# Stick-breaking attention beside HGRN2 on one core: the first key's score row copied by VectorE behind its softplus, in place of ScalarE between exponential and logarithm

## The chip, the core and the metric

The kernel runs on one core of one Trainium2 chip. The time is that of one execution on the device, in microseconds (us), as the median over runs. The engines are named as in the profile: PE (TensorE; PEld is its weight load), ACT (ScalarE), DVE (VectorE), POOL (GpSimd), SP (SyncE). Each works through a queue of its own in order, and engines wait for each other by semaphores.

## What is computed

One step of a layer with two parallel branches, over 1024 new frames and 8 running streams of 16 frames. The part that matters is the attention of the 1024 frames, with 8 heads of 64:

```python
def stick_breaking_block(q, k, v, q_pos, k_pos):
    z = jnp.einsum('bthd,bshd->bhts', q, k) * (SB_HEAD_DIM ** -0.5)
    mask = k_pos[None, :] < q_pos[:, None]
    log_fail = jnp.where(mask, jax.nn.log_sigmoid(-z), 0.0)
    after = lax.cumsum(log_fail, axis=3, reverse=True) - log_fail
    a = jnp.where(mask, jnp.exp(jax.nn.log_sigmoid(z) + after), 0.0)
    return jnp.einsum('bhts,bshd->bthd', a, v)
```

So the weight of a key is the exponential of its score, less the sum of softplus(score) over itself and all later keys. The other branch (a linear recurrence), the input projections, the gates, the output projection and the norms fill the rest.

## The kernel before

Projections are products of float32 matrices split into a high and a low part, three matmuls for each block (line 671, 384 columns each). The program goes over four pairs of heads. A pair has an attention stage (`B_STEPS`, 27 steps), in which the projections for the recurrence are put between the attention's matmuls on PE as filler, and a recurrence stage, in which those for the next pair's attention are.

An attention step n (of 24) handles one tile of 128 keys by up to 512 queries for one head. Scores stand with keys on partitions and queries on columns. Steps go from the last keys to the first: steps 0 to 7 are queries 0 to 511, steps 8 to 23 queries 512 to 1023, two heads in turn. Tiles on the diagonal (steps 0 to 7 and 8 to 15) are narrower for the late keys: 128, 256, 384, then 512 columns. The sum over later keys is carried from tile to tile by one row: the log weight of the tile's first key (partition 0), less its raw score, is what the next tile of that head has to add. That is why the raw score row must be saved before PE adds to it in place.

The instructions of a step, by tile name and line:

- PE, lines 794 and 795: scores of step n into one of four banks `ZB`. It waits for the weights and for `later_row` of step n-4.
- ACT, 1293: `E` = exp(scores). 1296: copy of the first key's score row into `zr` (steps with keys left below: 0 to 5 and 8 to 21). 1298: logarithm of 1 + `E`, which waits for the exponential.
- DVE, 1676: softplus, the larger of `E` (capped) and the score; 1680: on diagonal tiles a product with the causal mask.
- ACT, 1306: weights `Aw` of step n-2; 1310: `SPH`, the rounded high part of the softplus (but for a head's first tile).
- DVE, 1517: `later_row` of step n-2, `zr` = log weight - `zr`, on one partition. 1688: `SPL`, the low part of the softplus of step n.
- ACT, 1315: `RT`, the high part of `later_row`, which waits for 1517. Then the recurrence's elementwise work and the emptying of filler products, and the next step's exponential.
- DVE, 1523: the low part of `RT`. Then scans for the recurrence (1719), copies (1463) and splits of weights (1450, 1455).
- PE, 808: the sums for step n-2, in `ZB` in place: over `SPH`, `RT` and `SPL`, or over `E` for a head's first tile.

All order is that of the program text: each engine's queue is written out by hand, and nothing schedules it again.

Of the kernel before, what the change touches and what calls it, by code (L numbers as in the profile page):

```python
# [226 lines left out]
def build(nc, xT, wch, ckT, cv, st, c1, c2, yT, okT, ov, osp, oss, spill):  # L227
    with ExitStack() as ctx:
# [197 lines left out]
        s_sp1 = sem("softplus_raw")  # L426
        s_sp = sem("softplus")
        s_S = sem("later_row")
        s_rz = sem("later_rows_zeroed")
        s_sph = sem("softplus_high")  # L430
        s_spl = sem("softplus_low")
# [223 lines left out]
        def _(pe):  # L655
# [115 lines left out]
            for p in range(PAIRS):  # L771
# [5 lines left out]
                for n in range(B_STEPS):  # L777
                    if n < NS:
                        wd, j, h = STEPS[n]
                        c0, t = first_col(n), NS * p + n  # L780
                        if n == 0:
                            pe.wait_ge(s_qkh, 6 * (p + 1))
                            pe.wait_ge(s_qkl, 6 * (p + 1))
                        if n == 3:
                            need(pe, s_kn, NT * p)
                            need(pe, s_knl, p)
                            need(pe, s_hl, 3 * p)
                        need(pe, s_a, t - 3)
                        if n >= 4:
                            need(pe, s_S, SUMS * p + sums_until(n - 4))  # L790

                        c0 = row_col(n)
                        keys, queries = slice(j * P, (j + 1) * P), slice(wd * QW + c0, (wd + 1) * QW)
                        nc.tensor.matmul(ZB[n % 4][:, c0:QW], KS[h][:, keys], QS[h][:, queries], start=True, stop=False)  # L794
                        nc.tensor.matmul(ZB[n % 4][:, c0:QW], KS[h][:, keys], QL[h][:, queries],
                                         start=False, stop=True).then_inc(s_qk, 1)
                    mid = len(B_PIECES[n]) // 2
                    for x in B_PIECES[n][:mid]:
                        product(4 + 8 * p + x // 9, x // 3 % 3, x % 3)
                    if 2 <= n <= NS + 1:  # L800


                        m = n - 2
                        wd, j, h = STEPS[m]
                        c0, t, q = first_col(m), NS * p + m, tile_rank(m)

                        def add(weights, rows, lo):
                            return nc.tensor.matmul(ZB[m % 4][:, lo:QW], weights, rows[:, lo:QW], start=False, stop=True,  # L808
                                                    skip_group_check=True)

                        if q == 0:
                            pe.wait_ge(s_cr, 3)
                            pe.wait_ge(s_sp, t + 1)
                            i = add(negtri, E[m % 2], c0)
                        else:
                            pe.wait_ge(s_sph, SPLITS * p + rows_until(m))
                            add(negtri_r[:, :], SPH[m % 2], c0)
                            pe.wait_ge(s_Sl, SUMS * p + sums_until(m - 2))
                            add(rows_r[:, :], RT[h], row_col(m - 2))
                            pe.wait_ge(s_spl, SPLITS * p + rows_until(m))  # L820
                            i = add(negtri_r[:, :], SPL[m % 2], c0)
                        i.then_inc(s_cum, 1)
                    for x in B_PIECES[n][mid:]:
                        product(4 + 8 * p + x // 9, x // 3 % 3, x % 3)
                    if n >= 4 and n % 2 == 0:
                        wd, j, _ = STEPS[n - 4]
                        c0 = first_col(n - 4)
                        if n == 4:
                            need(pe, s_oc, 3 * p)
                            pe.wait_ge(s_te, 6 * p + 3)  # L830
                        if j == 4 * wd + 3:
                            need(pe, s_gA, 2 * p + wd)
                        pe.wait_ge(s_a, NS * p + n - 2)
                        if diagonal(n - 3):
                            pe.wait_ge(s_am, DIAGS * p + diagonals_until(n - 3))
                        for h in range(2):
                            r = slice(DH * h, DH * h + DH)
                            nc.tensor.matmul(OB[r, c0:QW], v_nat[:, j * P + DH * h:j * P + DH * h + DH],  # L838
                                             Aw[(n - 4 + h) % 3][:, c0:QW], start=(j == 4 * wd + 3), stop=(j == 0),
                                             skip_group_check=True).then_inc(s_av, 1)  # L840
                    for w12 in ended(B_PIECES[n - 2]) if n >= 2 else ():
                        turn_recurrence(p, w12)
# [199 lines left out]
        def _(act):  # L1042
# [239 lines left out]
            for p in range(PAIRS):  # L1282

                recurrence_over(act, p - 1, norm=False)
                for n in range(B_STEPS):
                    if n < NS:
                        c0, t = first_col(n), NS * p + n
                        act.wait_ge(s_qk, t + 1)
                        if n >= 2 and tile_rank(n - 2) == 0:
                            act.wait_ge(s_cum, t - 1)  # L1290
                        elif n >= 2:
                            act.wait_ge(s_spl, SPLITS * p + rows_until(n - 2))
                        nc.scalar.activation(E[n % 2][:, c0:QW], ZB[n % 4][:, c0:QW], ACT.Exp).then_inc(s_E, 1)  # L1293
                        if STEPS[n][1] > 0:
                            need(act, s_Sl, SUMS * p + (sums_until(n - 4) if n >= 4 else 0))
                            nc.scalar.activation(zr[n % 4][0:1, row_col(n):QW], ZB[n % 4][0:1, row_col(n):QW], ACT.Copy)
                        act.wait_ge(s_E, t + 1)
                        nc.scalar.activation(E[n % 2][:, c0:QW], E[n % 2][:, c0:QW], ACT.Ln, bias=1.0).then_inc(s_L, 1)  # L1298
                    if 2 <= n <= NS + 1:
                        m = n - 2  # L1300
                        c0, t = first_col(m), NS * p + m
                        act.wait_ge(s_cum, t + 1)
                        need(act, s_av, t - 2)
                        if m < 2:
                            need(act, s_hg, 3 * p)
                        nc.scalar.activation(Aw[m % 3][:, c0:QW], ZB[m % 4][:, c0:QW], ACT.Exp).then_inc(s_a, 1)  # L1306
                    if n < NS and tile_rank(n) > 0:
                        c0, t = first_col(n), NS * p + n
                        act.wait_ge(s_sp, t + 1)
                        nc.scalar.activation(SPH[n % 2][:, c0:QW], E[n % 2][:, c0:QW], ACT.Copy).then_inc(s_sph, 1)  # L1310
                    if 2 <= n <= NS + 1 and STEPS[n - 2][1] > 0:
                        m, cols = n - 2, slice(row_col(n - 2), QW)
                        act.wait_ge(s_rz, 2 * (p + 1))
                        act.wait_ge(s_S, SUMS * p + sums_until(m))
                        nc.scalar.activation(RT[STEPS[m][2]][0:1, cols], zr[m % 4][0:1, cols], ACT.Copy).then_inc(s_Sh, 1)
                    recurrence_aside(p, n)
                    for w12 in ended(B_PIECES[n]):
                        window_recurrence(p, w12)
# [118 lines left out]
        def _(dve):  # L1437
# [74 lines left out]
            def later_row(p, m):  # L1512

                cols = slice(row_col(m), QW)
                row = zr[m % 4][0:1, cols]
                dve.wait_ge(s_a, NS * p + m + 1)
                V.tensor_tensor(row, ZB[m % 4][0:1, cols], row, ALU.subtract).then_inc(s_S, 1)

            def later_row_low(p, m):
# [144 lines left out]
            for p in range(PAIRS):  # L1664
# [5 lines left out]
                for n in range(B_STEPS):  # L1670
                    if n < NS:

                        c0, t = first_col(n), NS * p + n
                        h, q, e = STEPS[n][2], tile_rank(n), E[n % 2]
                        dve.wait_ge(s_L, t + 1)
                        i = V.scalar_tensor_tensor(e[:, c0:QW], e[:, c0:QW], 88.0, ZB[n % 4][:, c0:QW], ALU.min, ALU.max)  # L1676
                        if diagonal(n):
                            i.then_inc(s_sp1, 1)
                            dve.wait_ge(s_sp1, DIAGS * p + diagonals_until(n))
                            V.tensor_tensor(e[:, c0:c0 + P], e[:, c0:c0 + P], causal, ALU.mult).then_inc(s_sp, 1)  # L1680
                        else:
                            i.then_inc(s_sp, 1)
                    if 2 <= n <= NS + 1 and STEPS[n - 2][1] > 0:
                        later_row(p, n - 2)
                    if n < NS and q > 0:
# [385 lines left out]
```

## Time and profile before

| | |
|---|---|
| median of 3 runs | 1090.89 us (1090.44 to 1092.22) |
| profiled execution | 1091.26 us, span of its instructions 1089.4 us |
| busy in the span | PE 1064.0 us, PEld 974.8, DVE 650.7, ACT 571.7, POOL 133.6 |
| granted TensorE clock | 0.995 of full speed |
| attention stages | four, some 84 us each; recurrence stages four, some 78 us |

Busy time is the union of an engine's instructions. A matmul's end is modelled, so PE's busy time includes the tails of a pipeline, and short waits can hide in it. The time of a run is a little longer than the span, since it has the launch too. Which engine sets the pace of a stretch is read from the waits in it, not from the busy shares.

### The profile page before, as it was taken

What the parts mean: (1) busy time and instruction counts of PE and PEld (TensorE: products, weight loads), DVE (VectorE), ACT (ScalarE), POOL (GpSimd) and SP (SyncE); (2) the same over time, 40 slices, a digit from 0 to 9 for tenths busy, and PEclk for the clock granted to TensorE, in tenths of its full rate; (3) what the DMA queues carried; (4) which work ended last, traced back from release to release, by engine and by line L of the source; (5) the groups of instructions that cost most, each with busy time, mean ns of one, the idle gap of its engine ahead of it and who ended that gap; (6) DMA issues with size and microseconds to landing.
All of it is one profiled execution on the core that took longest, in us unless ns stands there. A gap on an engine that the chain in (4) does not pass through costs nothing.

```text
span 1089.4 us, 16617 instructions
## 1 busy us (share of the span) xinstructions
PE 1064.0 (98%) x6260; PEld 974.8 (89%) x6260; DVE 650.7 (60%) x1139; ACT 571.7 (52%) x1264; POOL 133.6 (12%) x145
## 2 busy tenths in 40 slices
PE   8999999999999999999999999999999999999995
PEld 5998779998779998779998779999999999999994
DVE  6677798387798377797387797335522231362117
ACT  4557884467883467883567884554022123252221
POOL 0001102011112011012011012001200110121220
PEclk9999999999999999999999999999999999999997
DMA  8041032132031132031142140153111111111144
GB/s 295 1 130 49 20 109 63 57 97 96 20 127 50 62 96 86 23 136 40 61 112 70 39 135 24 40 187 109 39 39 39 40 45 52 39 40 40 39 193 174
DMA packets 41487, 84.86 MB, mean 78 GB/s; under 512 B 2112, under 2 KB 22208, under 8 KB 41280
## 3 DMA queue, kind: packets, MB, share of 16 engines
q1 hardware_dynamic: 40832, 81.43, 22.9%
q10 hardware_dynamic: 576, 2.36, 0.6%
q8 instruction: 51, 0.84, 0.3%
q14 instruction: 28, 0.23, 0.1%
HBM read 67.27 MB, written 16.52 MB: 77 GB/s over the span
## 4 chain that ended last, share of the span: by engine, by line
PE 78%; ACT 9%; DVE 9%; issue 3%; DMA 1%; ACTq 0%; POOL 0%; DVEq 0%; SPq 0%; POOLq 0%
PE bank L671 50%; PE bank L1012 9%; DVE E L1676 3%; PE bank L808 3%; ACT E L1298 2%; ACT SPH L1310 2%; PE bank L838 2%; ACT E L1293 2%; DVE E L1680 1%; PE bank L794 1%; PE bank L681 1%; PE bank L708 1%; PE bank L912 1%; PE bank L954 1%; PE bank L976 1%
## 5 line engine op out<-in xcount | busy, mean ns | idle before, releaser
L671 PE MATMUL bank<-xh,wh 128*128 128x384 f32 x1296 | 438.8, 339 | 3.1 <-issue 2.8
L671 PE MATMUL bank<-xh,wl 128*128 128x384 f32 x1296 | 439.8, 339 | 0.0
L671 PE MATMUL bank<-xl,wh 128*128 128x384 f32 x1296 | 439.2, 339 | 0.0
L671 PEld LDWEIGHTS bank<-xh,wh 128*128 128x128 f32 x1296 | 243.6, 188 | 11.2 <-issue 9.3
L671 PEld LDWEIGHTS bank<-xh,wl 128*128 128x128 f32 x1296 | 243.6, 188 | 4.5 <-issue 2.0
L671 PEld LDWEIGHTS bank<-xl,wh 128*128 128x128 f32 x1296 | 243.5, 188 | 3.2 <-issue 0.2
L1183 ACT ACTIVATE slot<-bank,ngate 128x384 f32<-128x384 f32 x48 | 27.7, 576 | 177.9 <-PE bank L671 175.3
L1450 DVE CAST wh<-wr 128x1024 fp32r<-128x1024 f32 x64 | 43.7, 683 | 99.0 <-PE bank L671 98.1
L1455 DVE TENSOR_TENSOR wl<-wr,wh 128x1024 fp32r<-128x1024 f32 x64 | 90.8, 1419 | 1.9
L1676 DVE SCALAR_TENSOR_TENSOR E<-E,bank 128x512 f32<-128x512 f32 (+3 forms) x96 | 53.1, 553 | 47.7 <-ACT E L1298 47.6
L1858 DVE TENSOR_TENSOR slot<-bank,slot 128x384 f32<-128x384 f32 x24 | 13.4, 556 | 96.6 <-PE bank L1012 96.6
L1310 ACT ACTIVATE SPH<-E 128x512 fp32r<-128x512 f32 (+2 forms) x80 | 45.4, 567 | 48.6 <-DVE E L1680 35.3
L1959 POOL TENSOR_TENSOR slot<-slot,slot 128x384 f32<-128x384 f32 x24 | 32.7, 1363 | 285.6 <-DVE slot L1859 285.4
L1012 PE MATMUL bank<-gh,wl 128*128 128x384 f32 x192 | 65.0, 339 | 0.0
L1012 PE MATMUL bank<-gh,wh 128*128 128x384 f32 x192 | 65.0, 339 | 0.0
L1012 PE MATMUL bank<-gl,wh 128*128 128x384 f32 x192 | 65.0, 339 | 0.0
L1688 DVE TENSOR_TENSOR SPL<-E,SPH 128x512 fp32r<-128x512 f32 (+2 forms) x80 | 49.0, 612 | 14.0 <-ACT SPH L1310 10.5
L1936 POOL TENSOR_TENSOR Aw<-Aw,k 128x128 f32<-128x128 f32 x64 | 30.0, 468 | 185.7 <-ACT Aw L1306 185.7
L1293 ACT ACTIVATE E<-bank 128x512 f32<-128x512 f32 (+3 forms) x96 | 44.9, 468 | 9.5 <-PE bank L808 7.9
L1298 ACT ACTIVATE E<-E 128x512 f32<-128x512 f32 (+3 forms) x96 | 48.9, 510 | 0.5
L1910 POOL TENSOR_TENSOR zA<-zA,tmpT 128x384 f32<-128x384 f32 x12 | 15.5, 1292 | 253.8 <-ACT tmpT L1078 253.8
L1428 ACT ACTIVATE ysq<-bank 128x384 f32<-128x384 f32 x21 | 10.3, 490 | 68.5 <-PE bank L671 68.5
(226 smaller groups left out, 1687.0 us busy)
## 6 DMA issues: line engine op xcount, KB each, us to landing
wr<-wch SPq DMA_DIRECT2D x64, 512.0 KB, 3.6
KTc<-ckT SPq DMA_DIRECT2D x4, 2048.0 KB, 9.6
Vc<-cv SPq DMA_DIRECT2D x4, 2048.0 KB, 8.3
graw<-gated SPq DMA_DIRECT2D x8, 576.0 KB, 7.7
xres<-xT SPq DMA_DIRECT2D x1, 4608.0 KB, 15.7
yT<-yb SPq DMA_DIRECT2D x6, 576.0 KB, 3.0
xw<-xT SPq DMA_DIRECT2D x4, 768.0 KB, 11.6
okT<-kT ACTq DMA_DIRECT2D x4, 576.0 KB, 3.0
```

The source lines that it names most:

```text
L671: i = nc.tensor.matmul(CH[n % 2][:, 0:WIN], weights[:, k, :], rows[:, k, w * WIN:(w + 1) * WIN], start=(m == 0), stop=(m == 23))
L808: return nc.tensor.matmul(ZB[m % 4][:, lo:QW], weights, rows[:, lo:QW], start=False, stop=True, skip_group_check=True)
L1012: i = nc.tensor.matmul(bk[:, 0:WIN], weights[:, t, :], rows[:, ROW_OF[t], w * WIN:(w + 1) * WIN], start=(m == 0), stop=(m == 11))
L1293: nc.scalar.activation(E[n % 2][:, c0:QW], ZB[n % 4][:, c0:QW], ACT.Exp).then_inc(s_E, 1)
L1298: nc.scalar.activation(E[n % 2][:, c0:QW], E[n % 2][:, c0:QW], ACT.Ln, bias=1.0).then_inc(s_L, 1)
L1310: nc.scalar.activation(SPH[n % 2][:, c0:QW], E[n % 2][:, c0:QW], ACT.Copy).then_inc(s_sph, 1)
L1450: V.tensor_copy(high_of(g)[:, :, :], raw_of(g)[:, :, :]).then_inc(s_whi, 1)
L1455: V.tensor_tensor(low_of(g)[:, :, :], raw_of(g)[:, :, :], high_of(g)[:, :, :].bitcast(F32), ALU.subtract).then_inc(s_wlo, 1)
L1676: i = V.scalar_tensor_tensor(e[:, c0:QW], e[:, c0:QW], 88.0, ZB[n % 4][:, c0:QW], ALU.min, ALU.max)
L1688: V.tensor_tensor(SPL[n % 2][:, c0:QW], e[:, c0:QW], SPH[n % 2][:, c0:QW].bitcast(F32), ALU.subtract).then_inc(s_spl, 1)
L1936: G.tensor_tensor(Aw[m % 3][:, c0:c0 + P], Aw[m % 3][:, c0:c0 + P], causal, ALU.mult).then_inc(s_am, 1)
L1959: G.tensor_tensor(slots[dm][:, cols], slots[dm][:, cols], slots[GATE_B_SLOT[dm]][:, cols], ALU.add).then_inc(s_mg, 1)
```

## The change

The ACT copy at line 1296 is removed, with its wait for the low part of `RT` of step n-4. A DVE copy of the same row is put behind the softplus (and its mask product) of the step, ahead of `later_row` of step n-2. It raises a new semaphore, `s_zr`. PE waits for it before the first sum that changes the bank, and `later_row` waits for its own row's copy.

```diff
@@ -426,6 +426,7 @@
         s_S = sem("later_row")
+        s_zr = sem("first_key_row_copied")
         s_rz = sem("later_rows_zeroed")
@@ -811,9 +812,11 @@
                         if q == 0:
                             pe.wait_ge(s_cr, 3)
                             pe.wait_ge(s_sp, t + 1)
+                            pe.wait_ge(s_zr, SUMS * p + sums_until(m))
                             i = add(negtri, E[m % 2], c0)
                         else:
                             pe.wait_ge(s_sph, SPLITS * p + rows_until(m))
+                            pe.wait_ge(s_zr, SUMS * p + sums_until(m))
                             add(negtri_r[:, :], SPH[m % 2], c0)
@@ -1291,9 +1294,6 @@
                         nc.scalar.activation(E[n % 2][:, c0:QW], ZB[n % 4][:, c0:QW], ACT.Exp).then_inc(s_E, 1)
-                        if STEPS[n][1] > 0:
-                            need(act, s_Sl, SUMS * p + (sums_until(n - 4) if n >= 4 else 0))
-                            nc.scalar.activation(zr[n % 4][0:1, row_col(n):QW], ZB[n % 4][0:1, row_col(n):QW], ACT.Copy)
                         act.wait_ge(s_E, t + 1)
@@ -1514,6 +1514,7 @@
                 dve.wait_ge(s_a, NS * p + m + 1)
+                dve.wait_ge(s_zr, SUMS * p + sums_until(m))
                 V.tensor_tensor(row, ZB[m % 4][0:1, cols], row, ALU.subtract).then_inc(s_S, 1)
@@ -1680,6 +1681,8 @@
                         else:
                             i.then_inc(s_sp, 1)
+                    if n < NS and STEPS[n][1] > 0:
+                        V.tensor_copy(zr[n % 4][0:1, row_col(n):QW], ZB[n % 4][0:1, row_col(n):QW]).then_inc(s_zr, 1)
                     if 2 <= n <= NS + 1 and STEPS[n - 2][1] > 0:
                         later_row(p, n - 2)
```

ACT's queue in step 17 of the first pair, before. `E_111` is the step's tile, `zr_119` its row, `zr_121` the row of step 15; the names in brackets are the semaphores that an instruction waits for:

```order
L1293 ACTIVATE E_111<-bank 128x512 [waits softplus_low,scores]
L1296 ACTIVATE zr_119<-bank 1x512 [waits later_row_low]
L1298 ACTIVATE E_111<-E_111 128x512 [waits scores_exp]
L1306 ACTIVATE Aw_122<-bank 128x512 [waits values_added,log_weights]
L1310 ACTIVATE SPH_113<-E_111 128x512 [waits softplus]
L1315 ACTIVATE RT_117<-zr_121 1x512 [waits later_row,later_rows_zeroed]
```

The same place now:

```order
L1296 ACTIVATE E_111<-bank 128x512 [waits softplus_low,scores]
L1298 ACTIVATE E_111<-E_111 128x512 [waits scores_exp]
L1306 ACTIVATE Aw_122<-bank 128x512 [waits values_added,log_weights]
L1310 ACTIVATE SPH_113<-E_111 128x512 [waits softplus]
L1315 ACTIVATE RT_117<-zr_121 1x512 [waits later_row,later_rows_zeroed]
```

The row copy between exponential and logarithm is gone; the rest keeps its order.

DVE's queue in step 17, before, from the softplus to the scan:

```order
L1676 SCALAR_TENSOR_TENSOR E_111<-E_111,bank 128x512 [waits scores_log]
L1517 TENSOR_TENSOR zr_121<-bank,zr_121 1x512 [waits weights]
L1688 TENSOR_TENSOR SPL_115<-E_111,SPH_113 128x512 [waits softplus_high]
L1523 TENSOR_TENSOR RT_117<-zr_121,RT_117 1x512 [waits later_row_high]
L1719 SCALAR_TENSOR_TENSOR lf<-k_96,lf 128x128 [waits forget_log]
```

And now:

```order
L1677 SCALAR_TENSOR_TENSOR E_111<-E_111,bank 128x512 [waits scores_log]
L1685 COPY zr_119<-bank 1x512
L1518 TENSOR_TENSOR zr_121<-bank,zr_121 1x512 [waits first_key_row_copied,weights]
L1691 TENSOR_TENSOR SPL_115<-E_111,SPH_113 128x512 [waits softplus_high]
L1524 TENSOR_TENSOR RT_117<-zr_121,RT_117 1x512 [waits later_row_high]
L1722 SCALAR_TENSOR_TENSOR lf<-k_96,lf 128x128 [waits forget_log]
```

The copy has come in between the softplus and `later_row` of the step before last, without a wait of its own.

## Rows read from the trace of the kernel before

**Rows 1.** The page's part 4: the chain that ended last, by engine and line.

```profile
PE 78%; ACT 9%; DVE 9%; issue 3%; DMA 1%; ACTq 0%; POOL 0%; DVEq 0%; SPq 0%; POOLq 0%
```

**Rows 2.** Table of stretches: the second pair's attention stage (length, busy us, instructions).

```profile
242.00:326.00 84.00, 82.12 (x444) 65.78 (x442) 67.69 (x138) 68.54 (x158) 10.54 (x19) 1.00 0.27 84
```

**Rows 3.** Timeline of ACT in step 17 (start, duration, instruction, idle time before it).

```profile
290.61 0.57 ACT L1293 ACTIVATE E<-bank 128x512 f32<-128x512 f32 x1
291.09 0.57 ACT L1296 ACTIVATE zr<-bank 1x512 f32<-1x512 f32 x1
291.57 0.61 ACT L1298 ACTIVATE E<-E 128x512 f32<-128x512 f32 x1
...
292.94 0.63 ACT L1310 ACTIVATE SPH<-E 128x512 fp32r<-128x512 f32 x1 [0.28 <-DVE E L1676]
293.59 0.63 ACT L1315 ACTIVATE RT<-zr 1x512 fp32r<-1x512 f32 x1
...
294.54 0.57 ACT L1293 ACTIVATE E<-bank 128x512 f32<-128x512 f32 x1
```

**Rows 4.** Timeline of DVE in step 17.

```profile
292.22 0.69 DVE L1676 SCALAR_TENSOR_TENSOR E<-E,bank 128x512 f32<-128x512 f32 x1 [0.55 <-ACT E L1298]
292.82 0.67 DVE L1517 TENSOR_TENSOR zr<-bank,zr 1x512 f32<-1x512 f32 x1
293.60 0.69 DVE L1688 TENSOR_TENSOR SPL<-E,SPH 128x512 fp32r<-128x512 f32 x1
```

**Rows 5.** Timeline of ACT in step 22, which has no row copy.

```profile
310.17 0.57 ACT L1293 ACTIVATE E<-bank 128x512 f32<-128x512 f32 x1
310.77 0.63 ACT L1298 ACTIVATE E<-E 128x512 f32<-128x512 f32 x1
```

**Rows 6.** Timeline of ACT in step 5 (384 columns) and step 10 (256).

```profile
250.96 0.47 ACT L1293 ACTIVATE E<-bank 128x384 f32<-128x384 f32 x1
...
251.70 0.51 ACT L1298 ACTIVATE E<-E 128x384 f32<-128x384 f32 x1
...
264.52 0.38 ACT L1293 ACTIVATE E<-bank 128x256 f32<-128x256 f32 x1 [0.60 <-PE bank L808]
...
265.06 0.40 ACT L1298 ACTIVATE E<-E 128x256 f32<-128x256 f32 x1
```

**Rows 7.** Groups by form, DVE's copies out of PSUM (busy us, mean ns | idle).

```profile
L1463 DVE COPY i_nat<-bank 128x384 f32<-128x384 f32 x12 | 6.4, 531 | 0.0
...
L1777 DVE COPY Os<-bank 128x256 f32<-128x256 f32 x4 | 1.7, 414 | 0.0
...
L1805 DVE COPY St<-bank 128x128 f32<-128x128 f32 x4 | 1.2, 292 | 5.3 <-PE bank L927 5.3
```

**Rows 8.** Timeline of all engines in step 14.

```profile
280.36 0.54 DVE L1517 TENSOR_TENSOR zr<-bank,zr 1x384 f32<-1x384 f32 x1
280.47 0.63 ACT L1310 ACTIVATE SPH<-E 128x512 fp32r<-128x512 f32 x1 [0.72 <-DVE E L1680]
281.01 0.51 ACT L1315 ACTIVATE RT<-zr 1x384 fp32r<-1x384 f32 x1
...
281.05 0.47 PE L794 MATMUL bank<-QS,KS 128*128 128x512 f32 x1 [0.37 <-DVE zr L1517]
```

**Rows 9.** Timelines: PE's step 18 score product, and DVE and PE around 300 us.

```profile
289.25 0.47 PE L794 MATMUL bank<-QS,KS 128*128 128x512 f32 x1 [0.33 <-DVE zr L1517]
...
299.30 0.53 DVE L1463 COPY i_nat<-bank 128x384 f32<-128x384 f32 x1
299.75 1.22 DVE L1455 TENSOR_TENSOR wl<-wr,wh 128x1024 fp32r<-128x1024 f32 x1
...
301.07 0.41 PE L671 MATMUL bank<-xh,wh 128*128 128x384 f32 x1 [0.71 <-issue]
```

**Rows 10.** Timelines: DVE in step 20, PE in step 22.

```profile
304.99 0.67 DVE L1517 TENSOR_TENSOR zr<-bank,zr 1x512 f32<-1x512 f32 x1
...
306.62 0.40 PE L794 MATMUL bank<-QS,KS 128*128 128x512 f32 x1
```

## The prediction

> **What bounds the kernel now.** I read the share table of the chain of waits first. The chain lies on PE for 78%, but on ACT for 9% and on DVE for 9% [rows 1]: there are stretches where PE goes at the pace of a loop between the other two engines. The chain in order of time puts them in the attention stage of each head pair, in its steps 2 to 18. The table of stretches then shows one such stage (the second pair's, 84 us): PE 82.1 us, ACT 68.5, DVE 67.7 [rows 2]. None is full by that measure, but an engine that waits in a ring of dependences needn't be full to set the pace.
>
> The ring is read from ACT's and DVE's timelines over step 17 [rows 3, 4]. ACT starts the exponential at 290.61, the row copy at 291.09, the logarithm at 291.57. DVE's softplus starts at 292.22, and its `later_row` (of step 15's row) at 292.82, ending at 293.49. ACT's SPH copy starts at 292.94, its RT copy at 293.59, and, behind an instruction of the recurrence, the next exponential at 294.54. So a step takes 3.93 us. Within it ACT waits once, 0.28 us, for DVE's softplus; DVE waits 0.55 us for ACT's logarithm. Neither waits for PE.
>
> What decides this case is why RT starts when it does. SPH holds ACT for 0.65 us in step 17 (292.94 to 293.59), but for only 0.54 us in step 14, where the same 512 columns are copied, yet `later_row` is 384 wide (280.47 to 281.01) [rows 3, 8]. In step 17 RT starts 0.10 us behind the end of `later_row` (293.49), in step 14 0.11 us behind it (280.36 + 0.54 = 280.90). I read from this that in the wide steps RT waits for `later_row`, and that in the others the two arrive together: **there is no slack between `later_row` and RT**. PE hangs on the same row: in step 16 its score product waits 0.37 us for it, and in step 18 0.33 us [rows 8, 9].
>
> **What ACT saves.** It isn't the copy's own duration. The logarithm reads what the exponential wrote, so it can't follow at once. In a step without a row copy (step 22), the exponential starts at 310.17 and the logarithm at 310.77, 0.60 us later [rows 5]; with it, 0.96 us [rows 3]. The saving in a 512-wide step is 0.36 us. For narrower steps the gaps with the copy are 0.54 us (256 columns) and 0.74 us (384 columns) [rows 6]; without it I take the exponential's duration plus the 0.03 us that step 22 shows on top of it (0.60 against 0.57 [rows 5]): 0.38 + 0.03 = 0.41 and 0.47 + 0.03 = 0.50. So 0.13 us and 0.24 us are saved.
>
> **What DVE pays.** The trace has no such copy on one partition. DVE's copies out of PSUM take 0.531 us for 384 columns, 0.414 us for 256 and 0.292 us for 128 [rows 7], that is 0.12 us for each 128 columns, so about 0.65 us for 512 (estimate). `later_row`, on one partition with one more input, takes 0.67 us for 512 [rows 4], so one partition is no cheaper than 128. What the queue loses is less: the 0.53 us copy of 384 columns is followed 0.45 us after its start by the next instruction (299.30 to 299.75) [rows 9]. I take 0.08 us off each: 0.33 us (256), 0.45 us (384), 0.57 us (512). By the Trainium skill, "VectorE: DVE Perf Modes", section "The DRAIN you can't avoid", the next instruction waits until the pipeline is empty (unless, as it adds, it is not held); taken at full length the copies would cost 0.41, 0.53 and 0.65 us, and the sum below would be 15 us in place of 11. Here the trace speaks against the full length: `later_row` starts 0.60 us after a softplus of 0.69 us [rows 4].
>
> Bounds for the copy: from below 0.21 us at every width (the 128-column copy, 0.29 - 0.08, as if further columns were free), from above the full durations.
>
> **Where it lies.** Directly ahead of `later_row`, with nothing on DVE between softplus (or its mask product) and `later_row` to hide it. `later_row` and with it RT start later by the copy and earlier by ACT's saving: +0.20 us in a 256 step (0.33 - 0.13), +0.21 us in a 384 step, +0.21 us in a 512 step (0.57 - 0.36). Behind RT on ACT stand the recurrence's and the windows' instructions and the next exponential, all in order, so the whole ring is that much longer. DVE's residual (SPL) waits for the later of SPH and `later_row`'s place in the queue, about even with before (the softplus's start plus 0.60 + 0.57 + 0.60 = 1.77 us, less 0.36, against 293.60 - 292.22 = 1.38 us).
>
> **How many steps.** Twenty steps of a pair have the copy: 0 to 5 and 8 to 21. Steps 0 and 1 have no `later_row` behind the copy, and the exponential of step 2 waits for PE. Steps 8 and 9 likewise: step 10's exponential waits 0.60 us for PE [rows 6], though PE itself comes to it late by what steps 2 to 5 have added. Steps 2 to 5 and 10 to 18 count: four of 256 columns, four of 384, five of 512. 4 x 0.20 + 4 x 0.21 + 5 x 0.21 = 2.7 us. Two small things go against each other inside it: in the 384 steps with a 256-wide `later_row` RT may have a few hundredths of slack, and in step 4 the softplus waits for a weight split on DVE, so the saving ahead of it is lost.
>
> Steps 19 to 21 are covered. At 301.07 PE starts a product for which DVE's split of the weights (start 299.75, 1.22 us) ends at 300.97 [rows 9]; so PE takes over DVE's whole delay of step 18 here. After that PE has work in hand: step 22's score product starts at 306.62 without a wait, while the row that it needs (`later_row` of step 20, from 304.99 for 0.67 us) ended at 305.66 [rows 10], 0.96 us sooner. The 3 x 0.21 = 0.6 us of steps 19 to 21 fit in there. If that cover is gone, 0.6 us more count.
>
> PE's new wait for the copied row costs nothing: the sum of step n is added two steps after the copy, some 7 us. The second wait on `later_row` is for a row copied two steps before.
>
> **Sum.** 2.7 us for each of four pairs, 10.9 us. The profiled execution took 1091.26 us (span 1089.4), 0.37 us above the median 1090.89, so 1102.2 there and 1101.8 as a median.
>
> **The rivals.**
> *Shorter ACT queue wins (faster).* If RT and the next exponential did not hang on `later_row`, only the savings would count: 4 x 0.13 + 4 x 0.24 + 5 x 0.36 = 3.3 us a pair, 13 us, 1077.8. The deciding place is RT's start: as soon as the copy displaces `later_row` by less than 0.13, 0.24 and 0.36 us the kernel gains. The copy at its lower bound gives 4 x 0.08 - 4 x 0.03 - 5 x 0.15 = -0.55 us a pair, 1088.7. For it: ACT has the larger busy time of the two [rows 2]. Against it: RT's start 0.10 us behind `later_row`.
> *No change.* The copies, 8 x 0.33 + 4 x 0.45 + 8 x 0.57 = 9.0 us a pair, bring DVE to 76.7 of 84 us; if only loads counted, PE at 82.1 us would still bound, and the time stays at 1090.9. The Trainium skill, "Perfetto Trace Analysis", section "Identifying the Most-Contended Engine", has the engine with the highest occupancy as the one to improve. By that rule, the trace disagrees here: with PE highest, PE still waits 0.37 and 0.33 us for a DVE row [rows 8, 9].
> *Dearer.* If DVE and not ACT's logarithm released the softplus, no saving would come through: 4 x 0.33 + 4 x 0.45 + 5 x 0.57 = 6.0 us a pair, 24 us, 1115. Against it: DVE's 0.55 us of idle time ahead of the softplus [rows 4].
> *Main mechanism at the upper bound.* Full durations (4 x 0.28 + 4 x 0.29 + 5 x 0.29 = 3.7 us) and steps 19 to 21 uncovered: 4.3 us a pair, 1108.
>
> **How the numbers follow.** My forecast gets 0.70 (its own range 1096 to 1106), its upper variant 0.07, the dearer case 0.06; no change 0.07; ACT's queue alone 0.06, the cheap copy 0.04. So slower 0.83, same 0.07, faster 0.10, with 0.2% (2.2 us) as what a measurement can tell from no change. The range goes down to 1094, where half of the forecast steps turn out hidden or have slack, and up to 1108.
>
> **What would show it.** Right: the logarithm starts 0.60 us after the exponential in 512 steps; the copy of 512 columns takes about 0.65 us; RT starts about 0.10 us after `later_row` in every step, and ACT idles ahead of RT; step 17 takes about 4.14 us in place of 3.93; PE waits longer for `later_row`; an attention stage is 2.7 us longer and the rest unchanged. Wrong: a copy of 0.3 us, RT bound by SPH, or a stage of 84 us as before.

## The result, and the profile after

The changed kernel takes 1104.55 us (median of 4 runs, 1103.81 to 1105.75), the kernel before 1091.41 beside it (4 runs, 1090.44 to 1092.22): a ratio of 1.0122 [1.0107, 1.0137], 13.1 us slower. The profiled execution took 1103.81 us, with a span of 1102.0 against 1089.4 us and the same granted clock, 0.995. The span is 12.6 us longer.

The chain that ended last, by engine, in the changed kernel (it answers to [rows 1]):

```profile
PE 74%; DVE 12%; ACT 9%; issue 4%; DMA 1%; ACTq 0%; POOL 0%; DVEq 0%; SPq 0%; POOLq 0%
```

PE lost four points of the chain and DVE gained three. The stretch that answers to [rows 2], with the same number of matmuls in it, is 3.3 us longer; DVE (the third pair of numbers behind the comma) is busy for 6.9 us more in it, ACT (the fourth) for 3.9 less, PE (the first) nearly as before:

```profile
244.62:331.94 87.32, 82.42 (x444) 65.66 (x442) 74.61 (x155) 64.60 (x140) 10.61 (x19) 1.00 0.25 81
```

ACT in step 17 of the second pair (answers to [rows 3]):

```profile
295.97 0.57 ACT L1296 ACTIVATE E<-bank 128x512 f32<-128x512 f32 x1
296.57 0.63 ACT L1298 ACTIVATE E<-E 128x512 f32<-128x512 f32 x1
...
297.96 0.63 ACT L1310 ACTIVATE SPH<-E 128x512 fp32r<-128x512 f32 x1 [0.27 <-DVE E L1677]
299.21 0.63 ACT L1315 ACTIVATE RT<-zr 1x512 fp32r<-1x512 f32 x1 [0.62 <-DVE zr L1518]
...
300.16 0.57 ACT L1296 ACTIVATE E<-bank 128x512 f32<-128x512 f32 x1
```

DVE in the same step (answers to [rows 4]):

```profile
297.24 0.69 DVE L1677 SCALAR_TENSOR_TENSOR E<-E,bank 128x512 f32<-128x512 f32 x1 [0.30 <-ACT E L1298]
297.84 0.67 DVE L1685 COPY zr<-bank 1x512 f32<-1x512 f32 x1
298.44 0.67 DVE L1518 TENSOR_TENSOR zr<-bank,zr 1x512 f32<-1x512 f32 x1
299.04 0.67 DVE L1691 TENSOR_TENSOR SPL<-E,SPH 128x512 fp32r<-128x512 f32 x1
```

The logarithm follows the exponential after 0.60 us instead of 0.96. The softplus therefore starts 1.27 us behind the exponential (1.61 before), 0.34 us sooner. Then the copy takes its turn of 0.60 us, so `later_row` starts 2.47 us behind the exponential (2.21 before). RT starts 0.10 us after `later_row` ends at 299.11, and ACT stands idle for 0.62 us ahead of it. That wait is new, and PE's wait for the same row has grown. From the table of waits (us in total, times, longest), after:

```profile
ACT RT L1315 <- DVE zr L1518: 28.7, 64, 0.6
PE bank L795 <- DVE zr L1518: 15.3, 20, 1.0
```

The 64 times are 16 in each pair: steps 2 to 5 and 10 to 21, all those in which a copy stands ahead of a `later_row`. Before, the table listed no wait of RT for this row, and for PE:

```profile
PE bank L794 <- DVE zr L1517: 4.1, 12, 0.6
```

The exponentials wait for PE's sums no more often than before (8 times in either kernel, 8.7 us after and 7.9 before). So the late row reaches them by RT in ACT's own queue, and not by PE's score products.

The groups by form give the copy's price:

```profile
L1685 DVE COPY zr<-bank 1x512 f32<-1x512 f32 x32 | 21.5, 672 | 0.0
L1685 DVE COPY zr<-bank 1x256 f32<-1x256 f32 x32 | 13.0, 405 | 0.0
L1685 DVE COPY zr<-bank 1x384 f32<-1x384 f32 x16 | 8.6, 539 | 0.0
```

The following table is worked out from the starts of the exponentials in ACT's timeline of the second pair: the time from the first exponential of a group of steps to that of the next group. It has two of the experiments too.

| steps (width of the copied row) | before | after | x1, copied on both | x4, behind `later_row` |
|---|---|---|---|---|
| 2, 3 (256) | 5.50 | 5.96 | 6.17 | 5.29 |
| 4 (384) | 3.06 | 3.46 | 3.42 | 3.14 |
| 5 (384) | 2.96 | 3.22 | 3.40 | 2.78 |
| 6 to 9 | 10.60 | 10.60 | 10.60 | 10.60 |
| 10, 11 (256) | 6.40 | 6.78 | 7.00 | 6.29 |
| 12, 13 (384) | 6.90 | 7.30 | 7.74 | 6.79 |
| 14 to 18 (512) | 20.59 | 21.97 | 23.61 | 19.03 |
| 19 to 22 | 15.67 | 16.73 | 17.38 | 16.55 |
| rest, to the next pair's first exponential | 86.39 | 85.36 | 85.40 | 85.87 |
| pair, with steps 0 and 1 | 161.84 | 165.14 | 168.48 | 160.11 |

A pair got 3.30 us longer: 3.28 us in the thirteen steps 2 to 5 and 10 to 18, nothing in 6 to 9, and 1.06 us in steps 19 to 22, of which the rest gives 1.03 us back.

### The profile page after: what moved, and what is told of

It is laid out like the page before. It is cut to its first block, busy times and chain, and to the rows that moved or that the text cites. A ratio compares the mean times of both kernels' runs of the same rounds, so it can differ in the third digit from the quotient of the medians.

```text
span 1102.0 us, 16777 instructions
## 1 busy us (share of the span) xinstructions
PE 1064.8 (97%) x6260; PEld 974.1 (88%) x6260; DVE 681.6 (62%) x1219; ACT 555.0 (50%) x1184; POOL 135.4 (12%) x145
## 4 chain that ended last, share of the span: by engine, by line
PE 74%; DVE 12%; ACT 9%; issue 4%; DMA 1%; ACTq 0%; POOL 0%; DVEq 0%; SPq 0%; POOLq 0%
PE bank L672 48%; PE bank L1015 9%; ACT E L1298 3%; DVE zr L1685 3%; DVE E L1677 2%; ACT E L1296 2%; PE bank L809 2%; DVE zr L1518 2%; PE bank L841 1%; DVE SPL L1691 1%; PE bank L915 1%; PE bank L709 1%; PE bank L957 1%; PE bank L979 1%; PE bank L885 1%
## 5 line engine op out<-in xcount | busy, mean ns | idle before, releaser
L1315 ACT ACTIVATE RT<-zr 1x256 fp32r<-1x256 f32 (+2 forms) x80 | 41.8, 523 | 28.8 <-DVE zr L1518 28.7
L795 PE MATMUL bank<-QS,KS 128*128 128x512 f32 (+2 forms) x96 | 39.5, 411 | 16.1 <-DVE zr L1518 15.3
L1524 DVE TENSOR_TENSOR RT<-zr,RT 1x256 fp32r<-1x256 f32 (+2 forms) x80 | 43.9, 548 | 9.3 <-ACT RT L1315 7.2
```

The costliest lines, as they stand in the source:

```text
L1524: V.tensor_tensor(RT[h][32:33, cols], zr[m % 4][0:1, cols], RT[h][0:1, cols].bitcast(F32), ALU.subtract).then_inc(s_Sl, 1)
```

## The experiments

Three theories stood against each other. **Ring** (exponential and logarithm on ACT, softplus and `later_row` on DVE, RT and the next exponential on ACT again): where the copy stands decides; ahead of `later_row` it delays RT and the next exponential. **Load**: DVE has too much to do, wherever on DVE the copy stands. **Wait**: the new semaphore's waits cost. The kernel before ran beside the experiments too, with a median of 1091.0 us for x1 to x4 and 1091.36 for x5 to x8; the ratios are to these.

**x1, the row copied on both engines.** The changed kernel with ACT's copy kept: the added part alone.

```diff
+                        if STEPS[n][1] > 0:
+                            need(act, s_Sl, SUMS * p + (sums_until(n - 4) if n >= 4 else 0))
+                            nc.scalar.activation(zr[n % 4][0:1, row_col(n):QW], ZB[n % 4][0:1, row_col(n):QW], ACT.Copy)
```

> The changed kernel with ScalarE's copy of the row put back between exponential and logarithm, so the row is copied twice, by both engines: the cost of the change without its saving. Ring theory (VectorE's copy pushes later_row, and ScalarE's RT copy and next exponential hang on it): the full price of 0.33, 0.47 and 0.60 us in 4, 4 and 5 steps of a pair, 6.2 us a pair, so about 25 us over before, near 1116. Load theory (VectorE has too much to do, wherever the copy stands; ScalarE's work doesn't matter): as the changed kernel, 1104. Wait theory (the new semaphore's waits on TensorE and VectorE cost, not the copy): also 1104.

Measured 1117.5 us (1117.27 to 1119.03), ratio 1.0244 [1.0229, 1.026]: 26.5 us above before, 13 above the change. In ACT's and DVE's timelines of step 16 RT waits for `later_row` as in the changed kernel:

```profile
300.24 0.67 DVE L1688 COPY zr<-bank 1x512 f32<-1x512 f32 x1
300.84 0.67 DVE L1521 TENSOR_TENSOR zr<-bank,zr 1x512 f32<-1x512 f32 x1
...
301.60 0.63 ACT L1318 ACTIVATE RT<-zr 1x512 fp32r<-1x512 f32 x1 [0.61 <-DVE zr L1521]
```

So what ACT saves does come through, and the two parts of the change can be told apart: DVE's copy costs 26.5 us, ACT's shorter queue gives back 13.

**x2, no copy at all.** The kernel before without the copy; `later_row` subtracts a constant row instead of the raw scores. The raw score is thus left out of the result. It is the saved part alone.

```diff
-                V.tensor_tensor(row, ZB[m % 4][0:1, cols], row, ALU.subtract).then_inc(s_S, 1)
+                V.tensor_tensor(row, ZB[m % 4][0:1, cols], k2[0:1, cols], ALU.subtract).then_inc(s_S, 1)
```

> The row isn't copied at all; later_row subtracts a row of constants from SBUF in its place, so the raw score is left out of the sum over later keys. The saving without the cost, and no new semaphore. Ring theory: 0.13, 0.24 and 0.36 us in 4, 4 and 5 steps, 3.3 us a pair, 13 us in all, near 1078. Load theory: ScalarE's queue isn't the limit, so 1091 as before. Wait theory: 1091.

Measured 1081.53 us (1081.27 to 1081.92), ratio 0.9912 [0.9895, 0.9928]: 9.5 us gained, not 13. The chain that ended last, by engine:

```profile
PE 87%; DVE 6%; ACT 5%; issue 1%; DMA 1%; ACTq 0%; POOL 0%; SPq 0%; DVEq 0%; POOLq 0%
```

The table of waits lists none of PE for a `later_row` any more. Counted as in the table above, x2's pair takes 159.51 us, 2.33 less than before; the thirteen steps 2 to 5 and 10 to 18 give 2.35 of it, where the expectation had 3.3. Steps 4, 10 and 13 get no shorter (3.06, 3.08 and 3.52 us, as before), though 0.61 us was put down for them. In steps 4 and 13 the softplus starts behind other work of DVE and not behind the logarithm. Step 13, where the logarithm ended at 272.13:

```profile
271.60 0.53 ACT L1295 ACTIVATE E<-E 128x384 f32<-128x384 f32 x1
272.32 0.22 DVE L1711 COPY zAs<-zA 128x128 f32<-128x128 f32 x1
272.46 0.55 DVE L1673 SCALAR_TENSOR_TENSOR E<-E,bank 128x384 f32<-128x384 f32 x1
```

Step 10 goes at PE's pace: its exponential waits 0.81 us for a sum of PE, and that of step 11 starts (264.72) 0.09 us behind the end of PE's next such sum. Steps 19 to 22 are 0.60 us shorter, and the rest of the pair takes 0.61 us back. That some 1081 us is the floor for any place of the copy is not shown.

**x3, the DVE copy last.** Moved behind the low part of RT, where nobody in the step waits for it.

```diff
                     if 2 <= n <= NS + 1 and STEPS[n - 2][1] > 0:
                         later_row_low(p, n - 2)
+                    if n < NS and STEPS[n][1] > 0:
+                        V.tensor_copy(zr[n % 4][0:1, row_col(n):QW], ZB[n % 4][0:1, row_col(n):QW]).then_inc(s_zr, 1)
```

> VectorE copies the row, with the same semaphore, but behind the low part of RT, as the last of the step's attention work. Ring theory: RT isn't pushed, the ring gets shorter by ScalarE's saving; VectorE's idle time ahead of the softplus (0.55 us in step 17) takes most of the copy; 1.5 to 2.5 us less than before in each pair, 1081 to 1085, and faster than both kernels. Load theory: VectorE does as much as in the changed kernel, 1104. Wait theory: 1104.

Measured 1092.61 us (10 runs, 1092.0 to 1094.39), ratio 1.0015 [1.0006, 1.0025]: 1.6 us above before, within 0.2% of it. Both theories missed. Load is refuted, since the same instructions on the same engines now take 12 us less; but the ring theory had overlooked the next softplus. DVE and ACT in step 13:

```profile
274.60 0.55 DVE L1694 COPY zr<-bank 1x384 f32<-1x384 f32 x1
275.07 0.46 DVE L1714 COPY qbd<-qT 64x128 f32<-64x128 f32 x2
...
276.26 0.55 DVE L1677 SCALAR_TENSOR_TENSOR E<-E,bank 128x384 f32<-128x384 f32 x1
...
277.17 0.52 ACT L1310 ACTIVATE SPH<-E 128x384 fp32r<-128x384 f32 x1 [1.72 <-DVE E L1681]
```

Here DVE has no pause left ahead of the softplus: the logarithm ended at 275.18 (274.65 for 0.53 us), the softplus starts at 276.26, behind the copy and the recurrence's own copies, and SPH waits 1.72 us. The step takes 4.25 us, against 3.52 before. PE loses time too: its table of waits has 5.0 us in 11 times for the row that is copied so late.

**x4, the DVE copy between `later_row` and SPL.** One place later than the change has it.

```diff
                     if 2 <= n <= NS + 1 and STEPS[n - 2][1] > 0:
                         later_row(p, n - 2)
+                    if n < NS and STEPS[n][1] > 0:
+                        V.tensor_copy(zr[n % 4][0:1, row_col(n):QW], ZB[n % 4][0:1, row_col(n):QW]).then_inc(s_zr, 1)
```

> VectorE copies the row between later_row and SPL. Ring theory: RT isn't pushed; the copy fills the time in which VectorE waits for SPH (0.15 to 0.24 us) and pushes SPL and the low part of RT by the rest, which TensorE needs two steps later: 1081 to 1088, faster than before. Load theory: 1104. Wait theory: 1104.

Measured 1085.07 us (1084.03 to 1085.75), ratio 0.9943 [0.9928, 0.9958]: faster than both kernels. DVE and ACT in step 17:

```profile
288.45 0.68 DVE L1677 SCALAR_TENSOR_TENSOR E<-E,bank 128x512 f32<-128x512 f32 x1
289.05 0.67 DVE L1518 TENSOR_TENSOR zr<-bank,zr 1x512 f32<-1x512 f32 x1
289.65 0.67 DVE L1687 COPY zr<-bank 1x512 f32<-1x512 f32 x1
289.81 0.63 ACT L1315 ACTIVATE RT<-zr 1x512 fp32r<-1x512 f32 x1
...
290.25 0.67 DVE L1691 TENSOR_TENSOR SPL<-E,SPH 128x512 fp32r<-128x512 f32 x1
```

`later_row` follows the softplus again, RT starts 0.09 us after its end without a listed wait, and the copy stands partly in the time in which DVE before waited for SPH (SPL came 0.78 us after `later_row`'s start [rows 4], 0.60 would have been its turn). Between the change and x4 nothing differs but the order of two neighbours in DVE's queue, and 19.5 us lie between them. The Trainium skill, "Perfetto Trace Analysis", section "Identifying the Most-Contended Engine", takes the engine with the highest occupancy as the one to optimize first. That is PE in both runs (busy 1064.8 us in the change, 1060.7 in x4), and DVE's busy time is nearly alike too (681.6 and 679.8 us), so busy time alone doesn't tell the two apart. PE's waits, which the prediction set against that rule, don't contradict it: it names the engine to improve and doesn't say that this engine never waits.

**x5, ACT copies the row one step later.** No copy on DVE; ACT copies the row of step n-1 in step n, behind `Aw`, where it waits for the softplus (0.28 us in step 17 [rows 3]).

```diff
+                    if 1 <= n <= NS and STEPS[n - 1][1] > 0:
+                        o = n - 1
+                        act.wait_ge(s_sp, NS * p + n)
+                        need(act, s_Sl, SUMS * p + (sums_until(o - 4) if o >= 4 else 0))
+                        nc.scalar.activation(zr[o % 4][0:1, row_col(o):QW], ZB[o % 4][0:1, row_col(o):QW], ACT.Copy).then_inc(s_zr, 1)
```

> ScalarE copies the row, but of the step before, in the time in which it waits for VectorE's softplus (behind the weights, ahead of SPH); no copy on VectorE. Ring theory: the gap of 0.72 us in diagonal steps takes the copy whole, that of 0.28 us in the others half of it; TensorE's own work, near the limit in the run without any copy, is the floor. 1082 to 1086, about as the copy behind later_row. Load theory: ScalarE has the same work as before, and VectorE too, so 1091.

Measured 1086.9 us (1086.48 to 1088.25), ratio 0.9964 [0.995, 0.9977]: just beyond what was expected. The gap takes the copy whole: the thirteen steps of the second pair take 43.03 us, against 43.06 in x2. The loss against x2 lies elsewhere, and PE has a new wait:

```profile
PE bank L809 <- ACT zr L1311: 4.8, 16, 0.7
```

**x6 and x7, divided by width.** The row is copied by DVE as in x4 or by ACT as in x5, by step.

```diff
+def on_act(n):
+    return n >= 14
```

That is x6; x7 has `n < 14`.

> Up to step 13 VectorE copies behind later_row, from step 14 ScalarE copies the row of the step before in its gap, since VectorE goes without a pause from step 17 on where it copies. Ring theory, with TensorE as the floor: 1081 to 1084, a little less than with all copies on VectorE behind later_row (1085). Load theory: between 1091 and 1104.

> The other way round: up to step 13 ScalarE copies in its gap, from step 14 VectorE behind later_row. Ring theory: VectorE without a pause in the wide steps stays the limit there, so 1084 to 1086, as with all copies on VectorE behind later_row, and over the opposite split. Load theory: between 1091 and 1104.

Measured 1087.21 us (1086.52 to 1087.66) for x6, ratio 0.9963 [0.9951, 0.9976], and 1083.52 us (1083.28 to 1084.47) for x7, ratio 0.9931 [0.9918, 0.9943]. The order is the opposite of what was expected. It isn't the wide steps: step 17 takes 3.59 us in x6 and 3.67 in x7, and step 18 3.55 and 3.54. What differs is PE's waits for the copy. Once in each pair in x6 PE is ready for its sum of step 14 before the row is copied. ACT and PE there:

```profile
281.77 0.57 ACT L1327 ACTIVATE zr<-bank 1x512 f32<-1x512 f32 x1
...
282.48 0.47 PE L825 MATMUL bank<-SPH,negtri_r 128*128 128x512 f32 x1 [1.29 <-ACT zr L1327]
```

The table of waits puts this at 5.2 us in 4 times in x6, at 4.8 us in 16 times in x5, and at 4.1 us in 12 times in x7, where it falls in narrow steps. In x4 PE waits for no copy, but stops once in the stage where before it waited for DVE's split of weights [rows 9]:

```profile
297.35 0.41 PE L672 MATMUL bank<-xh,wh 128*128 128x384 f32 x1 [0.73 <-issue]
```

This stop isn't in x7's timeline: its early waits (0.26, 0.18 and 0.57 us in the second pair) take its place. x6's 1.29 us is more than that stop, and nothing behind it makes the difference up. PE's sum for the pair's last tile starts 78.89 us after the pair's first exponential in x4, 79.00 in x7, 79.69 in x6 and 79.76 in x5. So in x5 and x6 the copy of the wide rows comes too late for PE, and part of what the ring gains is lost there. No run moves that copy alone, so this is read from the traces and not shown by an experiment. The intervals of x4 and x7 overlap; which of the two is the best isn't settled either.

**x8, ACT copies behind RT.** The same work on the same engines as before, at another place of ACT's queue, with the new semaphore and with a wait of ACT for the softplus ahead of the copy.

```diff
+                    if n < NS and STEPS[n][1] > 0:
+                        act.wait_ge(s_sp, NS * p + n + 1)
+                        need(act, s_Sl, SUMS * p + (sums_until(n - 4) if n >= 4 else 0))
+                        nc.scalar.activation(zr[n % 4][0:1, row_col(n):QW], ZB[n % 4][0:1, row_col(n):QW], ACT.Copy).then_inc(s_zr, 1)
```

> ScalarE copies the row in its own step, but behind RT, where nothing waits that it could hide in. Ring theory: the logarithm is 0.13, 0.24 and 0.36 us sooner, and the whole 0.26, 0.37 and 0.48 us that the copy holds the queue come behind RT: 0.13 us more in each of 13 steps, 1.7 us a pair, near 1098, slower than before with the same work on the same engines. Load theory: 1091.

Measured 1099.05 us (1098.57 to 1100.54), ratio 1.0074 [1.006, 1.0087]. ACT from RT in step 16 to the next exponential:

```profile
292.87 0.63 ACT L1315 ACTIVATE RT<-zr 1x512 fp32r<-1x512 f32 x1
293.41 0.57 ACT L1319 ACTIVATE zr<-bank 1x512 f32<-1x512 f32 x1
293.89 0.60 ACT L1153 ACTIVATE kb<-kb,lbv 128x384 f32<-128x384 f32 x1
...
294.76 0.57 ACT L1296 ACTIVATE E<-bank 128x512 f32<-128x512 f32 x1
```

Between RT and the next exponential the copy costs its whole turn of 0.48 us; between exponential and logarithm it cost 0.36. Step 17 takes 4.07 us here and 3.93 before, and the thirteen steps of the second pair 1.83 us more (1.7 expected). The new wait for the softplus costs ACT something besides, in steps 0, 1, 8 and 9, which have no RT (steps 6 to 9 take 11.37 us, 10.60 before):

```profile
ACT zr L1319 <- DVE E L1685: 9.4, 16, 0.8
```

In step 17 ACT has no such wait, so on ACT too the place decides. The wait theory has nothing left either: x4 has the same new semaphore and waits as the change.

## Why the prediction was right, and where its sum was off

*The ring.* Right. RT starts 0.10 us behind `later_row` in step 17 with ACT idle ahead of it, step 17 takes 4.19 us (forecast 4.14), and moving the copy behind `later_row` (x4) turns 13 us of loss into 6 of gain.

*What DVE pays.* Right: 0.41, 0.54 and 0.67 us a copy (forecast 0.41, 0.53, 0.65), and 0.60 us of queue for 512 (0.57). In x1 the thirteen steps are 5.93 us longer than before; the forecast cost was 6.0.

*What ACT saves.* The mechanism was right, the term mis-sized, and most of the error of the sum is here. Between x1 and the change the thirteen steps differ by 2.65 us; the forecast had 3.3. The gap from exponential to logarithm without the copy was right for 512 and 256 columns and 0.02 us too short for 384. ACT in steps 5 and 10, after:

```profile
254.44 0.49 ACT L1296 ACTIVATE E<-bank 128x384 f32<-128x384 f32 x1
254.96 0.53 ACT L1298 ACTIVATE E<-E 128x384 f32<-128x384 f32 x1
...
268.26 0.39 ACT L1296 ACTIVATE E<-bank 128x256 f32<-128x256 f32 x1 [0.79 <-PE bank L809]
268.67 0.42 ACT L1298 ACTIVATE E<-E 128x256 f32<-128x256 f32 x1
```

But a logarithm that follows so soon takes 0.02 us longer itself: 0.42, 0.53 and 0.63 us against 0.40, 0.51 and 0.61 [rows 3, 6]. So the softplus comes sooner by 0.34 us in step 17, not by 0.36. And step 4 gives nothing back, as the prediction said in passing but set off against a slack of a few hundredths: there the softplus starts behind the split of weights on DVE, not behind the logarithm:

```profile
251.18 1.23 DVE L1455 TENSOR_TENSOR wl<-wr,wh 128x1024 fp32r<-128x1024 f32 x1
252.32 0.55 DVE L1677 SCALAR_TENSOR_TENSOR E<-E,bank 128x384 f32<-128x384 f32 x1
```

That is 0.40 us for step 4 in place of 0.21. The wide steps cost 0.28 us each (1.38 / 5), not 0.21; a turn of 0.60 us for the copy less the 0.34 is 0.26 of it.

*What is hidden.* Right in the outcome, but closer than forecast. Steps 8 and 9 cost nothing. Steps 19 to 22 cost 1.06 us, not 0.6, of which the rest of the pair gives back 1.03; the forecast cover was 0.96 us. PE and DVE in step 22 show that it is nearly used up:

```profile
311.67 0.67 DVE L1518 TENSOR_TENSOR zr<-bank,zr 1x512 f32<-1x512 f32 x1
...
312.49 0.47 PE L795 MATMUL bank<-QS,KS 128*128 128x512 f32 x1
```

The row ends 0.15 us ahead of the product that needs it, 0.96 before [rows 10]. In x1, where these steps cost 1.71 us, 0.99 is given back and the rest stays.

*Sum.* From one pair's first exponential to the next pair's, the first three pairs are 3.03, 3.30 and 3.23 us longer, where the forecast had 2.7 for each. They make 9.6 of the span's 12.6 us; the rest is the fourth pair with what lies around it. The sign "2.7 us longer and the rest unchanged" holds for the pair and not for its parts: up to the last exponential the second pair is 4.33 us longer, and from there on 1.03 us shorter.

*The rivals.* "No change" fell: the time rose by 13.1 us with PE's busy time at 1064.8 us, 1064.0 before. The cheap copy fell with 0.67 us for 512 columns. "Dearer" fell with x1: 13 us of saving come through. "Shorter ACT queue" counted a saving that is real, but x2 shows that even without any cost it would have ended at 1081.5 and not at 1077.8: the sum of savings (3.3 us a pair) had 0.61 us in steps 4, 10 and 13, which give nothing, and a few hundredths too much in the others.

## What to carry to other kernels

Where two engines pass work to each other in a ring, find the row that the other engine waits for, and put nothing ahead of it: there copies of 0.4 to 0.67 us made this kernel 13 us slower, and one place behind it the same copies made it 6 us faster than before. An instruction between two that depend on each other can cost less than its turn (here 0.36 us in place of 0.48), so taking it out saves less too. And a place where nobody in the step waits isn't free yet: ask which instruction is next in that queue (x3), and who needs the result one step sooner (x5, x6).

## What was not expected of the hardware

The logarithm takes 0.02 us more at each of the three widths where it follows its exponential directly than with the copy between them; why isn't shown. DVE's copy of one row has the price of one on 128 partitions: 0.539 us for 1x384 here and 0.531 for 128x384 [rows 7], and with a second input (`later_row`) it takes 0.67 us for 512 columns, as without.
